# Two weight quarters split ahead of each turn and used together, and the output projection ended token tile by token tile, in a two-model kernel on one core

## The chip, the cores and the metric

The kernel runs on one core of one Trainium2 chip. The metric is the device time of one execution in microseconds (us), the median over several runs. The engines are named as in the profile: PE is TensorE (matmuls; PEld its weight loads), ACT is ScalarE, DVE is VectorE, POOL is GpSimd, SP issues the weight transfers.

## The reference

Two models run one after the other on 256 tokens of width 1024. The change touches only the second, whose four blocks are

```python
def second_block(x, c, positions, ada_w, ada_b, norm_g, ffn_w1, ffn_w2, ...):
    cond = jax.nn.silu(c)
    for i in range(DEPTH_2):                       # 4 blocks
        mod = cond @ ada_w[i] + ada_b[i]
        sh_a, sc_a, g_a, sh_f, sc_f, g_f = jnp.split(mod, 6, axis=-1)
        h = modulate_2(rms_norm_2(x, norm_g[i, 0]), sh_a, sc_a)
        # i % 3: 0 latent attention (mla), 1 stick-breaking attention, 2 retention
        y = mixer(h, ...)                          # ends in "@ w_out"
        x = x + g_a[:, None, :] * rms_norm_2(y, norm_g[i, 1])
        h = modulate_2(rms_norm_2(x, norm_g[i, 2]), sh_f, sc_f)
        y = jnp.square(jax.nn.relu(h @ ffn_w1[i])) @ ffn_w2[i]   # hidden width 4096
        x = x + g_f[:, None, :] * rms_norm_2(y, norm_g[i, 3])
    return x
```

All of it is float32, and the kernel keeps nearly that accuracy by splitting operands (below).

## The kernel before

**Weights and splits.** Weights stream from memory by SP transfers of 2 MB into a ring of seven slots. A quarter of a slot is 128 partitions by 1024 values. Each quarter is split into a high part, an ACT cast to a shorter type (`hi_act`, L887, in the mixers; `ffn_hi`, L2538, into one of the four buffers of `w_hi`), and a low part, a DVE subtraction (`lo_dve`, L891; `ffn_lo`, L3262) that is written back into the ring. The activations `u` have a high and a low part too. Each product of a weight with an activation is made of three matmuls: high by high, high by low, low by high. All four mixers and the feed-forward network (FFN) work so, and each engine runs a fixed program of its own, with semaphores between them.

**A block** of the second model has two turns. At a turn the whole token row has to be known before the next products can start:

- *Mixer to FFN.* The output projection (`split_pe` with kind "tokens", L939) fills four PSUM banks, one for each half of the 1024 outputs and each tile of 128 tokens. Its quarters 0 to 3 (0 to 7 in retention) belong to the first half, the rest to the second; each quarter gives six matmuls to tile 0 and then six to tile 1. When a bank is full, ACT squares it (L973) for the norm and DVE scales it (L1048); a small logarithm and exponential on ACT (L981, L984) give the norm's factor; DVE adds the result to the residual `hT` (L1056); ACT squares `hT` again (L973); DVE and ACT scale by the second norm's factor (L1064, L1003); PE transposes (`turn_pe`, L1121); ACT applies the modulation chunk by chunk, eight chunks of 128 features (L1159), and DVE and ACT cast and subtract to make `u` in two parts (L1180, L1169, L1189). FFN products (L2104; in block 3, which is `PAIRED`, L2097 and L2100) start with chunk 0.
- *FFN to the next block's mixer.* The FFN runs four passes of sixteen quarters, of which 0 to 7 go up (a quarter is 24 matmuls of 256 columns) and 8 to 15 go down (L2080, 12 matmuls of 512 columns each). The last four down quarters of the last pass are done in three pieces: both halves of token tile 0, then each half of tile 1. Four matmuls by zeros close the banks (L2125). `down_act` and `down_dve` then run the same chain of norms.

**Around the turns.** In the FFN of blocks 0, 1 and 2 DVE also computes the next block's modulation, as dot products of `ada` rows in the ring with `cond_row`, a row that PE makes by eight transposes (`cond_row_pe`, L1130) at the block's mixer-to-FFN turn and that ACT copies from PSUM (L1195). Four matmuls by zeros open the down banks (L2068) ahead of the FFN's first product. The first weight quarter of the FFN is split after the chain of norms (ACT L2538, DVE L3262), quarter 1 after `u` has been made. In blocks 1 and 2 the same holds for the mixer's first quarter (ACT L887, DVE L891).

Of the kernel before, what the change touches and what calls it, by code (L numbers as in the profile page):

```python
# [254 lines left out]
def block_program(nc, a, out, LAST=8):  # L255

    with ExitStack() as ctx:
# [81 lines left out]
        mla_slots = [region_r(f"mla_w{i}", W + 5376 + 1024 * i, [KC, P]) for i in range(4)]  # L339
        st_in_slots = [region_r(f"st_in_w{i}", W + 10240 + 1024 * i, [KC, P]) for i in range(4)]  # L340
        st_out_slots = [region_r(f"st_out_w{i}", W + 4096 + 1024 * i, [KC, P]) for i in range(4)]
        rt_in_slots = [region_r("rt_in_w", W + 13824, [KC, P])] + half_slots
        rt_out_slots = half_slots + [region_r("rt_out_w", W, [KC, P])]
# [220 lines left out]
        PAIRED = (3,)  # L564
        for i, kind in enumerate(KINDS[:max(0, LAST - 4)]):
# [42 lines left out]
            fills(p + "gp", [6, 7, 6, 7])  # L608
            fills(p + "fnorm", [4, 5, 6, 7])

            more = i in DOTS
            if more:
                fills(p + "cb", [0, 1])
# [10 lines left out]
            fu = fills(p + "up", [4, 5, 6, 7] * 2 if i in PAIRED else [4, 5] * 4, 4)  # L624
# [22 lines left out]
        cond_row = region(W + 2048, [D])  # L647
# [215 lines left out]
        def split_act(act, names, evacuate, first=0):  # L863
# [11 lines left out]
            for q in qs[first:]:  # L875
                if q.before is not None:
                    q.before.used.wait(act)
                hi_act(act, q)
                if q.before is not None:
                    close(q.before)  # L880
            for q in qs:
                if id(q) not in ahead:
                    close(q)
# [10 lines left out]
        def split_dve(dve, names, closed=None, first=0, between=None):  # L894
# [12 lines left out]
            for n, q in enumerate(qs):  # L907
# [4 lines left out]
                if between and n in between:  # L912
                    between[n]()
            for q in qs:
# [3 lines left out]
        def split_pe(pe, name, hi=None, lo=None, chunks=None, between=None):  # L918
# [4 lines left out]
            for at, q in enumerate(plan[name + "_quarters"]):  # L923
                w_lo = q.part(ring_lo)
                if between and at in between:
                    between[at]()
                pe.wait_ge(S("dense_lo"), q.at)
                if q.kind == "tokens":
                    for t in range(TC):
                        f = plan[name][q.at_fill + t]  # L930
                        if q.first:
                            f.open(pe)
                        for k in range(2):
                            kk = q.chunk + k
                            ts = slice(t * P, (t + 1) * P)
                            low = w_lo[:, 4 * k:4 * k + 4, :]
# [2475 lines left out]
```

## Time and profile before

| | |
|---|---|
| median of 3 runs | 2847.11 us (2846.53 to 2851.85) |
| the profiled execution | 2844.24 us, of which its span is 2842.4 us |
| granted TensorE clock, mean | 0.978 of full speed |
| PE busy | 2555.1 us, 90% of the span |
| DVE, ACT, POOL busy | 1369.6, 985.5, 26.2 us |

The first model takes roughly the first half of the span and is bound by its weight transfers; the second model is bound by PE, and PE's idle time in it is short and lies at the turns. Busy time is an average over all stages, so a turn has to be read at its own place in the timeline.

### The profile page before, as it was taken

What the parts mean: (1) busy time and instruction counts of PE and PEld (TensorE: products, weight loads), DVE (VectorE), ACT (ScalarE), POOL (GpSimd) and SP (SyncE); (2) the same over time, 40 slices, a digit from 0 to 9 for tenths busy, and PEclk for the clock granted to TensorE, in tenths of its full rate; (3) what the DMA queues carried; (4) which work ended last, traced back from release to release, by engine and by line L of the source; (5) the groups of instructions that cost most, each with busy time, mean ns of one, the idle gap of its engine ahead of it and who ended that gap; (6) DMA issues with size and microseconds to landing.
All of it is one profiled execution on the core that took longest, in us unless ns stands there. A gap on an engine that the chain in (4) does not pass through costs nothing.

```text
span 2842.4 us, 34239 instructions
## 1 busy us (share of the span) xinstructions
PE 2555.1 (90%) x13036; PEld 1703.5 (60%) x13036; DVE 1369.6 (48%) x2348; ACT 985.5 (35%) x1810; POOL 26.2 (1%) x47
## 2 busy tenths in 40 slices
PE   7998987777899889877789899999999999999999
PEld 4656422222465633222245799878989988875787
DVE  3885100002276420000035788577777368855676
ACT  4224110110212320000014645555554456544543
POOL 0000000000000000000000000000000000000000
PEclk9999999999999999999999999999999999999999
DMA  8892799999954479999981586517866437851242
GB/s 351 335 374 101 317 428 429 428 429 428 402 207 183 179 295 428 429 428 428 429 374 64 206 326 247 231 60 282 315 260 248 149 139 283 339 204 78 89 179 101
DMA packets 59493, 796.14 MB, mean 280 GB/s; under 512 B 8636, under 2 KB 9916, under 8 KB 10748
## 3 DMA queue, kind: packets, MB, share of 16 engines
q1 hardware_dynamic: 55664, 790.13, 68.1%
q10 hardware_dynamic: 3724, 4.59, 0.5%
q8 instruction: 68, 1.11, 0.2%
q14 instruction: 37, 0.30, 0.0%
HBM read 793.64 MB, written 1.05 MB: 280 GB/s over the span
## 4 chain that ended last, share of the span: by engine, by line
PE 70%; DMA 21%; DVE 4%; ACT 3%; issue 2%; ACTq 0%; POOL 0%; SPq 0%; DVEq 0%; POOLq 0%
PE banks L2080 12%; DMA ring<-in_t_up 10%; PE banks L2104 9%; DMA ring<-in_t_gate 7%; PE banks L939 6%; PE banks L1537 6%; PE banks L954 5%; DMA ring<-in_t_down 4%; PE banks L1600 4%; PE banks L1555 3%; PE banks L2097 2%; PE banks L1645 2%; PE banks L702 1%; PE banks L1404 1%; PE banks L1871 1%
## 5 line engine op out<-in xcount | busy, mean ns | idle before, releaser
L1537 PE MATMUL banks<-ring,arena 128*64 128x512 f32 x1920 | 433.0, 596 | 104.5 <-DMA ring<-in_t_up 53.1
L2746 DVE TENSOR_TENSOR arena<-arena,banks 128x512 f32<-128x512 f32 x32 | 22.0, 688 | 780.7 <-PE banks L1537 780.7
L3262 DVE TENSOR_TENSOR ring_lo<-ring,w_hi 128x1024 fp32r<-128x1024 f32 x256 | 313.4, 1225 | 136.1 <-ACT w_hi L2538 133.9
L2538 ACT CAST w_hi<-ring 128x1024 fp32r<-128x1024 f32 x256 | 268.4, 1055 | 315.1 <-PE banks L2080 166.5
L1537 PEld LDWEIGHTS banks<-ring,arena 128*64 128x64 f32 x1920 | 138.0, 137 | 396.1 <-issue 268.8
L2104 PE MATMUL banks<-u_pair,w_hi 128*128 128x256 f32 x1536 | 279.0, 284 | 6.9 <-DVE u_pair L1189 3.6
L2212 ACT COPY arena<-banks 32x512 f32 x96 | 55.3, 576 | 588.4 <-PE banks L1555 587.6
L2104 PEld LDWEIGHTS banks<-u_pair,w_hi 128*128 128x128 f32 x1536 | 240.0, 192 | 11.0 <-issue 9.3
L1555 PE MATMUL banks<-ring,arena 128*64 128x512 f32 x896 | 210.9, 618 | 26.4 <-DVE arena L2748 17.9
L2104 PE MATMUL banks<-u_pair,ring_lo 128*128 128x256 f32 x768 | 217.4, 283 | 0.0
L2080 PE MATMUL banks<-w_hi,ffn_h_hi 128*128 128x512 f32 x512 | 201.1, 393 | 0.0
L2080 PE MATMUL banks<-ring_lo,ffn_h_hi 128*128 128x512 f32 x512 | 199.6, 390 | 0.0
L2080 PE MATMUL banks<-w_hi,ffn_h_lo 128*128 128x512 f32 x512 | 199.4, 389 | 0.0
L3272 DVE SCALAR_TENSOR_TENSOR ring<-ring,arena 128x1024 f32<-128x1024 f32 x144 | 174.6, 1219 | 0.0
L1555 PEld LDWEIGHTS banks<-ring,arena 128*64 128x64 f32 x896 | 66.7, 141 | 152.6 <-issue 130.0
L1195 ACT COPY arena<-banks 128x256 f32<-128x256 f32 (+3 forms) x234 | 97.3, 437 | 161.2 <-PE banks L824 28.5
L2104 PEld LDWEIGHTS banks<-u_pair,ring_lo 128*128 128x128 f32 x768 | 147.4, 192 | 0.0
L954 PE MATMUL banks<-uT_r,ring_lo 128*128 128x256 f32 x384 | 110.1, 287 | 0.0
L2080 PEld LDWEIGHTS banks<-w_hi,ffn_h_lo 128*128 128x128 f32 x512 | 96.1, 188 | 20.2
L2080 PEld LDWEIGHTS banks<-w_hi,ffn_h_hi 128*128 128x128 f32 x512 | 96.2, 188 | 19.9
L2080 PEld LDWEIGHTS banks<-ring_lo,ffn_h_hi 128*128 128x128 f32 x512 | 96.2, 188 | 19.3
L2207 ACT ACTIVATE arena<-banks 128x512 f32<-128x512 f32 x32 | 19.1, 597 | 218.2 <-PE banks L1537 218.2
(404 smaller groups left out, 4244.5 us busy)
## 6 DMA issues: line engine op xcount, KB each, us to landing
ring<-in_t_ffn SPq DMA_DIRECT2D x64, 2048.0 KB, 8.1
ring<-in_t_gate SPq DMA_DIRECT2D x60, 2048.0 KB, 30.3
ring<-in_t_up SPq DMA_DIRECT2D x60, 2048.0 KB, 30.4
ring<-in_t_down SPq DMA_DIRECT2D x56, 2048.0 KB, 26.8
ring<-in_t_ada_dots SPq DMA_DIRECT2D x48, 2048.0 KB, 9.8
ring<-in_t_ada SPq DMA_DIRECT2D x24, 2048.0 KB, 17.6
ring<-in_t_ret_in SPq DMA_DIRECT2D x12, 2048.0 KB, 8.9
arena<-in_t_down SPq DMA_DIRECT2D x8, 2048.0 KB, 39.8
```

Of the source, the lines that this page charges most:

```text
L939: mm = nc.tensor.matmul(PS[:, f.bank, :], x[:, ts], w, start=(q.first and k == 0 and step == 0), stop=(q.last and k == 1 and step == 2))
L954: mm = nc.tensor.matmul(PS[:, f.bank, 0:N], w, x, start=(k == 0 and step == 0), stop=(k == KC - 1 and step == 2))
L1195: nc.scalar.copy(dst, src).then_inc(f.free.sem, 1)
L1537: mm = nc.tensor.matmul(PS[64 * h:64 * h + 64, f.bank, :], x_cur[:, b, k, :], wview(u, 4)[:, k % 4, h * 512:(h + 1) * 512], start=(k == 0) ...
L1555: mm = nc.tensor.matmul(PS[64 * h:64 * h + 64, fd.bank, :], x_actT[:, b, fc % 4, (fc // 4) * 64:(fc // 4) * 64 + 64], wview(un[4 + fc // 4 ...
L1600: mm = nc.tensor.matmul(PS[:, fs[n].bank, :], w, x[:, k, :], start=(k == 0 and step == 0), stop=(k == KC - 1 and step == 2))
L1645: mm = nc.tensor.matmul(PS[:, fs[m].bank, :], w, x[:, k % 4, :], start=(k == 0 and step == 0), stop=(k == KC - 1 and step == 2))
L2080: mm = nc.tensor.matmul(PS[:, down[2 * half + t].bank, :], x[:, t * P:(t + 1) * P], w[:, m, :], start=False, stop=False, skip_group_check= ...
L2104: mm = nc.tensor.matmul(PS[:, f.bank, 0:N], w[:, q, :], x[:, q, :], start=(q == 0 and x is u_hi and w is hi), stop=(q == KC - 1 and w is lo))
L2538: nc.scalar.copy(w_hi[:, n % 4], w).then_inc(S("ffn_w_hi"), 1)
L3262: TT(w_lo, w, w_hi[:, n % 4].bitcast(F32), ALU.subtract).then_inc(S("ffn_w_lo"), 1)
L3272: STT(w, w, 1.0, cond_row, ALU.mult, ALU.mult, accum_out=dots[:, n:n + 1]).then_inc(S("dot"), 1)
```

## The change

Five things change, all in the second model.

1. **Early splits.** Quarters 0 and 1 of each block's FFN are split during the last part of the output projection (`late`, `beside`), and quarters 0 and 1 of the mixers of blocks 1 and 2 in the FFN-to-mixer turn (`next_weights`), where ACT first waits for all dot products. Weight buffers of the mixers move in memory so that `w_hi[0]`, `w_hi[1]` and the scaled rows are free by then. In the loops over passes both quarters are split at the end of a pass.
2. **Two quarters together.** Where an `u` is used for the first time, PE takes chunk k of quarter 0 and then chunk k of quarter 1, in two banks, instead of all of quarter 0 and then all of quarter 1. This is so in the mixers of all blocks that start from `u` in this way (stick-breaking, retention) and in every one of the four FFN passes. The up products rotate over four banks in all blocks.
3. **Tile by tile.** The last four quarters of the output projection (three in retention) are done for token tile 0 and then for tile 1, and tile 0's norms are finished first (`post_act`, `post_dve`).
4. **The condition row** is kept in a free half of `hT`, made in blocks 0 and 2 only, and its transposes and copies move into the output projection. The dot products read it as a view of four rows of 256.
5. **Smaller moves.** The four opening zero matmuls go between the transposes of the two token tiles; the four closing ones of each FFN are gone, and the last real product closes its bank; the down chain does tile 0's second norm before the last tile; the dot products' places among the quarters shift by one.

The core of the diff:

```diff
-        mla_slots = [region_r(f"mla_w{i}", W + 5376 + 1024 * i, [KC, P]) for i in range(4)]
+        mla_slots = [region_r(f"mla_w{i}", at, [KC, P]) for i, at in enumerate((10240, 11264, 12288, 15616))]
...
+        COND = (0, 2)
...
-            fu = fills(p + "up", [4, 5, 6, 7] * 2 if i in PAIRED else [4, 5] * 4, 4)
+            fu = fills(p + "up", [4, 5, 6, 7] * 2, 4)
...
-        def split_pe(pe, name, hi=None, lo=None, chunks=None, between=None):
+        def split_pe(pe, name, hi=None, lo=None, chunks=None, between=None, by_tile=0):
...
+                for t in range(TC):
+                    for at in range(len(qs) - by_tile, len(qs)):
+                        if t == 0:
+                            ready(at)
+                        tile_products(qs[at], t)
+                return
+            together = 2 if chunks is not None else 0
+            for k in range(KC if together else 0):
+                pe.wait_ge(S("u_split"), chunks + k + 1)
+                for at in range(together):
+                    if k == 0:
+                        ready(at)
+                        plan[name][qs[at].at_fill].open(pe)
+                    row_products(qs[at], k)
...
+        def post_act(act, c, m, f):
+
+            half, t = m // 2, m % 2
+            y_act(act, c, f, half, t, ahead=-t)
+            if half:
+                h_square(act, c, 0, t)
+                h_square(act, c, 1, t)
+                rms_act(act, c, 16, t, ahead=1 - t)
+            if m == 3:
+                hs_act(act, c, "fnorm")
...
+        def post_dve(dve, c, i, m, f, name):
+
+            y_dve(dve, c, i, 0, f, m // 2, m % 2)
+            if m >= 2:
+                tile_dve(dve, c, name, m % 2, "fnorm")
...
+                before(1)
+                hs_dve(dve, c, "norm", 0)
             y_dve(dve, c, i, 1, tok_fill(name, 1, 1), 1, 1)
-            rms_wait(dve, c)
-            h_dve(dve, name, 0, 1)
-            h_dve(dve, name, 1, 1)
-            if norm:
-                hs_dve(dve, c, "norm", 0)
-                square_wait(dve, c)
-                half_dve(16, 1)
-                c["tok_sq"] += 1
-                hs_dve(dve, c, "norm", 1)
-
-        def turn_pe(pe, c, name):
+            tile_dve(dve, c, name, 1, "norm" if norm else None)
+
+        def turn_pe(pe, c, name, mid=None):
...
+                        for step, (w, x) in enumerate(((lo, h_hi), (hi, h_hi), (hi, h_lo))):
+                            mm = nc.tensor.matmul(PS[:, f.bank, :], x[:, t * P:(t + 1) * P], w[:, m, :],
+                                                  start=False, stop=last and step == 2, skip_group_check=True)
...
                 def pass_pe(it, upto):
 
-                    for n in range(upto):
+                    for q in range(KC):
+                        pe.wait_ge(S("u_split"), split_at + q + 1)
+                        for n in range(2):
+                            if q == 0:
+                                pe.wait_ge(S("ffn_w_lo"), 64 * i + n + 1 + it * 16)
+                                fu[n].open(pe, it)
+                            up_pe(n, q)
+                    for n in range(2, upto):
...
-                    for half, t in pieces:
-                        f = down[2 * half + t]
-                        nc.tensor.matmul(PS[:, f.bank, :], zeros_bf[:, :], zero_row, start=False, stop=True,
-                                         skip_group_check=True).then_inc(f.full.sem, 1)
...
+                def rows_and_weights():
+                    if i in COND:
+                        for half, f in enumerate(plan[p + "cb"]):
+                            copy_act(act, f, cond_rows[i][:, 2 * half:2 * half + 2, :], two(PS[:, f.bank, :]))
+                    if kind != "ret":
+                        ffn_hi(i, 0, 0)
+                        ffn_hi(i, 1, 0)
...
+                def next_weights():
+                    qs = plan.get(f"b{i + 1}_qk_quarters", ())[0:2]
+                    if qs and i in DOTS:
+                        act.wait_ge(S("dot"), 48 * (i + 1))
+                    for q in qs:
+                        hi_act(act, q)
...
-            DOT_STEPS = (1, 2, 3, 4, 6, 8, 10, 12, 13, 14, 15)
+            DOT_STEPS = (2, 3, 4, 5, 6, 8, 10, 12, 13, 14, 15)
```

How the order of the instructions moves is shown at three places. The first is ACT at the end of block 1's output projection: `st_out_w` are the projection's high parts, `banks` is PSUM, `w_hi` the FFN's high parts. Before, from the last cast of the projection to the modulation of the chunks:

```order
L887 CAST st_out_w3_83<-ring 128x1024
L973 ACTIVATE arena,stat8<-banks 128x512 x3
...
L973 ACTIVATE arena,stat8<-banks 128x512
...
L973 ACTIVATE arena,stat8<-hT 128x512 x2
...
L1003 ACTIVATE arena<-hT,stat8 128x512
L1195 COPY arena<-banks 128x512 x2
L2538 CAST w_hi_88<-ring 128x1024
L1159 ACTIVATE arena<-banks,MOD,AM 128x256 x8
```

And after:

```order
L893 CAST st_out_w3_83<-ring 128x1024
L1007 ACTIVATE arena,stat8<-banks 128x512 x2
L2581 CAST w_hi_87<-ring 128x1024 x2
L1007 ACTIVATE arena,stat8<-banks 128x512
...
L1007 ACTIVATE arena,stat8<-hT 128x512 x2
...
L1007 ACTIVATE arena,stat8<-banks 128x512
...
L1037 ACTIVATE arena<-hT,stat8 128x512
L1194 ACTIVATE arena<-banks,MOD,AM 128x256 x8
```

The copies of the condition row are gone from here, both casts of FFN weights stand ahead of the third bank's square, and tile 0's squares of `hT` stand ahead of the last bank's.

The second place is PE from there into the FFN: `uT_r` and `st_o_lo` are the parts of the mixer's output, `base` the unit matrix of the transposes, `u_pair` the FFN's `u`. Before:

```order
L939 MATMUL banks<-st_out_w3_83,st_o_lo_104 128x512
L1130 MATMUL banks<-base,cond 128x128 x8
L1121 MATMUL banks<-base,arena 128x128 x16
L2068 MATMUL banks<-zeros_bf 128x512 x4
...
L2104 MATMUL banks<-u_pair_89,w_hi_88 128x256 x2
L2104 MATMUL banks<-u_pair_89,ring_lo1_50 128x256
```

And after:

```order
L949 MATMUL banks<-st_out_w3_83,st_o_lo_103 128x512
L1156 MATMUL banks<-base,arena 128x128 x8
L2102 MATMUL banks<-zeros_bf 128x512 x4
L1156 MATMUL banks<-base,arena 128x128 x8
...
L2139 MATMUL banks<-u_pair_88,w_hi_87 128x256 x2
L2139 MATMUL banks<-u_pair_88,ring_lo1_50 128x256
```

The transposes of the condition row are gone from this block, and the opening zero matmuls stand between the transposes of tile 0 and those of tile 1.

The third place is DVE in the turn from block 1's FFN to block 2's mixer: `MOD` and `GP` are the next block's modulation and gains, and the `ring_lo1_50` rows are the low parts of the mixer's first weight quarters. Before:

```order
L3301 COPY MOD<-small 128x12
L1048 TENSOR_TENSOR arena<-banks,arena 128x512
...
L2627 TENSOR_TENSOR GP<-MOD,V 128x8
L3307 TENSOR_SCALAR small<-small 128x1
L1041 TENSOR_SCALAR stat8<-stat8 128x1
L1048 TENSOR_TENSOR arena<-banks,arena 128x512
L1056 SCALAR_TENSOR_TENSOR hT<-arena,stat8,hT 128x2x256 x2
L1064 TENSOR_SCALAR arena<-hT,stat8 128x512 x2
L1041 TENSOR_SCALAR stat8<-stat8 128x1
L1064 TENSOR_SCALAR arena<-hT,stat8 128x512
L891 TENSOR_TENSOR ring_lo1_50<-ring,rt_in_w_84 128x8x128
```

And after:

```order
L3357 COPY MOD<-small 128x12
L897 TENSOR_TENSOR ring_lo1_50<-ring,hT_r_57 128x8x128
L1086 TENSOR_TENSOR arena<-banks,arena 128x512
...
L3363 TENSOR_SCALAR small<-small 128x1
L1079 TENSOR_SCALAR stat8<-stat8 128x1
L897 TENSOR_TENSOR ring_lo1_50<-ring,hT_r_57 128x8x128
L1102 TENSOR_SCALAR arena<-hT,stat8 128x512 x2
L1086 TENSOR_TENSOR arena<-banks,arena 128x512
L1094 SCALAR_TENSOR_TENSOR hT<-arena,stat8,hT 128x2x256 x2
L1079 TENSOR_SCALAR stat8<-stat8 128x1
L1102 TENSOR_SCALAR arena<-hT,stat8 128x512
```

Both low parts now stand inside the chain of norms, and tile 0's scaling stands ahead of the last bank's.

## Rows read from the trace of the kernel before

**Rows 1.** The page: the chain that ended last, by engine.

```profile
PE 70%; DMA 21%; DVE 4%; ACT 3%; issue 2%; ACTq 0%; POOL 0%; SPq 0%; DVEq 0%; POOLq 0%
```

**Rows 2.** The chain of waits: start and length in us, engine, what, line.

```profile
1793.05 48.12 PE banks L954 x384
1915.89 0.87 PE banks L1141 x8
1968.25 21.79 PE banks L2080 x96
1990.04 23.03 PE banks L2104 x192
```

**Rows 3.** Timeline of ACT, block 1, mixer to FFN: start, length.

```profile
1933.15 0.60 ACT L973 ACTIVATE arena<-banks 128x512 f32<-128x512 f32 x1
...
1939.89 1.06 ACT L2538 CAST w_hi<-ring 128x1024 fp32r<-128x1024 f32 x1
1940.83 3.76 ACT L1159 ACTIVATE arena<-banks,MOD,AM 128x256 f32<-128x256 f32 x8
```

**Rows 4.** Timeline of DVE, the same turn; in brackets idle time before and releaser.

```profile
1940.98 1.23 DVE L3262 TENSOR_TENSOR ring_lo<-ring,w_hi 128x1024 fp32r<-128x1024 f32 x1 [2.17 <-ACT w_hi L2538]
1942.12 0.49 DVE L1180 CAST u_pair<-arena 128x256 fp32r<-128x256 f32 x2
1942.52 0.42 DVE L1189 TENSOR_TENSOR u_pair<-arena,u_pair 128x256 fp32r<-128x256 f32 x1
```

**Rows 5.** Timeline of PE, the same turn.

```profile
1937.01 3.73 PE L1121 MATMUL banks<-base,arena 128*128 128x128 f32 x16 [3.03 <-DVE arena L1064]
...
1943.09 0.48 PE L2104 MATMUL banks<-u_pair,w_hi 128*128 128x256 f32 x2 [1.48 <-DVE u_pair L1189]
...
1947.84 0.50 PE L2104 MATMUL banks<-u_pair,w_hi 128*128 128x256 f32 x2 [1.09 <-DVE ring_lo L3262]
```

**Rows 6.** Timelines of ACT and PE, block 3, mixer to FFN.

```profile
2647.61 0.60 ACT L973 ACTIVATE arena<-banks 128x512 f32<-128x512 f32 x1
...
2661.33 0.49 PE L2097 MATMUL banks<-u_pair,w_hi 128*128 128x512 f32 x1 [1.11 <-DVE ring_lo L3262]
```

**Rows 7.** Timelines of DVE and ACT, turn from block 0's FFN to block 1.

```profile
1777.82 0.17 DVE L3301 COPY MOD<-small 128x12 f32<-128x12 f32 x1
...
1785.04 0.60 ACT L973 ACTIVATE arena<-banks 128x512 f32<-128x512 f32 x1 [1.08 <-PE banks L2125]
1787.71 0.88 DVE L1064 TENSOR_SCALAR arena<-hT,stat 128x512 f32<-128x512 f32 x2
1789.25 0.72 ACT L1003 ACTIVATE arena<-hT,stat 128x512 f32<-128x512 f32 x1
```

**Rows 8.** Timelines of DVE, POOL and ACT, turn from block 2's FFN to block 3.

```profile
2534.63 1.65 DVE L1064 TENSOR_SCALAR arena<-hT,stat 128x512 f32<-128x512 f32 x2
2534.78 1.23 POOL L3391 MEMSET arena<- 128x1024 f32 x1 [1060.49 <-DVE hT L1056]
2536.94 0.72 ACT L1003 ACTIVATE arena<-hT,stat 128x512 f32<-128x512 f32 x1
2538.27 0.56 ACT L1159 ACTIVATE arena<-banks,MOD,AM 128x256 f32<-128x256 f32 x1 [0.61 <-PE banks L1121]
```

**Rows 9.** Windows: us, busy PE PEld DVE ACT POOL, clock, DMA share, GB/s.

```profile
1937.00:1940.50 3.50, 3.49 (x16) 3.16 (x17) 0.90 (x3) 3.34 (x9) 0.00 (x0) 0.52 1.03 433
1943.00:1948.00 5.00, 3.82 (x25) 3.32 (x26) 4.51 (x12) 5.00 (x10) 0.00 (x0) 1.00 0.37 156
1789.00:1793.00 4.00, 1.84 (x12) 1.20 (x9) 2.55 (x6) 3.95 (x8) 0.00 (x0) 0.67 1.01 434
1793.00:1797.70 4.70, 4.65 (x24) 4.68 (x24) 4.21 (x12) 4.70 (x10) 0.00 (x0) 0.56 1.01 432
2539.50:2555.00 15.50, 15.50 (x67) 12.21 (x68) 1.46 (x4) 1.46 (x4) 0.00 (x0) 0.94 0.61 258
```

**Rows 10.** Timeline of DVE before block 1's second FFN pass (1990.04).

```profile
1985.80 1.23 DVE L3262 TENSOR_TENSOR ring_lo<-ring,w_hi 128x1024 fp32r<-128x1024 f32 x1 [0.31 <-ACT w_hi L2538]
```

More of the change, by code:

```diff
@@ L880, in split_act @@
                     close(q.before)
+                if beside and qs.index(q) in beside:
+                    beside[qs.index(q)]()
+            if late is not None:
+                late()
             for q in qs:
@@ L926, in split_pe @@
                     between[at]()
-                pe.wait_ge(S("dense_lo"), q.at)
-                if q.kind == "tokens":
-                    for t in range(TC):
[L930 to L936, printed above, removed]
-                            for step, (x, w) in enumerate(((hi(kk), chunk(q.slot, 4 * k, 4)), (hi(kk), low),
-                                                           (lo(kk), chunk(q.slot, 4 * k, 4)))):
-                                mm = nc.tensor.matmul(PS[:, f.bank, :], x[:, ts], w,
-                                                      start=(q.first and k == 0 and step == 0),
-                                                      stop=(q.last and k == 1 and step == 2))
-                        if q.last:
-                            mm.then_inc(f.full.sem, 1)
-                    if not q.last:
-                        mm.then_inc(q.used.sem, 1)
-                    continue
@@ L956, in split_pe, with tile_products @@
-                mm.then_inc(q.used.sem, 1)
+                pe.wait_ge(S("dense_lo"), qs[at].at)
+            def tile_products(q, t):
+                f = plan[name][q.at_fill + t]
+                w_lo = q.part(ring_lo)
+                if q.first:
+                    f.open(pe)
+                for k in range(2):
+                    kk = q.chunk + k
+                    ts = slice(t * P, (t + 1) * P)
+                    low = w_lo[:, 4 * k:4 * k + 4, :]
+                    for step, (x, w) in enumerate(((hi(kk), chunk(q.slot, 4 * k, 4)), (hi(kk), low),
+                                                   (lo(kk), chunk(q.slot, 4 * k, 4)))):
+                        mm = nc.tensor.matmul(PS[:, f.bank, :], x[:, ts], w,
+                                              start=(q.first and k == 0 and step == 0),
+                                              stop=(q.last and k == 1 and step == 2))
+                if q.last:
+                    mm.then_inc(f.full.sem, 1)
+                elif t == TC - 1:
+                    mm.then_inc(q.used.sem, 1)
@@ new lines, in row_products @@
+            def row_products(q, k):
+                f = plan[name][q.at_fill]
+                w_lo = q.part(ring_lo)
+                for step, (w, x) in enumerate(((chunk(q.slot, k), hi(k)), (chunk(q.slot, k), lo(k)),
+                                               (w_lo[:, k, :], hi(k)))):
+                    mm = nc.tensor.matmul(PS[:, f.bank, 0:N], w, x, start=(k == 0 and step == 0),
+                                          stop=(k == KC - 1 and step == 2))
+                if k == KC - 1:
+                    mm.then_inc(q.used.sem, 1)
```

222 lines of the change are left out of this document (109 added, 113 removed).

## The prediction

> **What bounds the kernel now.** I read the page first. Of the chain that ended last, PE holds 70% and transfers 21% [rows 1]; the transfers' share lies in the first model, which the change does not touch. Then the chain of waits over the second model: it is a string of long PE pieces in which matmuls follow each other at their own pace. 192 matmuls of 256 columns take 23.03 us, 0.12 each, and 96 of 512 columns take 21.79, 0.227 each [rows 2]. Nothing in this change removes such a matmul, so only the places between those pieces can pay: the turns. Last, the timelines of the turns, to see what each wait ends on.
>
> Block 1's mixer-to-FFN turn is the pattern. ACT's square of the last projection bank begins at 1933.15 [rows 3]; I call this instant E, the end of the projection. PE waits 3.03 us for the scaled rows and starts its transposes at 1937.01; its first FFN product comes at 1943.09 after 1.48 more of waiting, and quarter 1's at 1947.84, after 1.09 of waiting on quarter 1's low part [rows 5]. So E to the start of quarter 1 is 14.69 us (blocks 0 and 2 repeat it within 0.01), and its 24 matmuls take 2.88 more: 17.57 from E to the end of the first two quarters. Block 3 has no copies of the condition row: 13.72 [rows 6], and with 2.8 for its quarter 16.5.
>
> **The mixer-to-FFN turns, one by one in the new order.** After E only tile 1's second half is left, as today in the FFN-to-mixer turn: from the last square to ACT's scaling 1785.04 to 1789.25, 4.21 us [rows 7]. From that scaling to the first chunk's modulation with no weight cast between them is 2536.94 to 2538.27, 1.33 [rows 8]. From there to the first product: two chunks on ACT at 3.76 / 8 = 0.47 [rows 3], about 0.3 for the cast, and 0.57 from the low part's start (1942.52, [rows 4]) to the product (1943.09, [rows 5]): 1.8. DVE's 1.23 on a weight's low part, which today stands ahead of that cast [rows 4], and ACT's cast of 1.06 ahead of the modulation [rows 3] are gone from the path. The first product stands at E + 7.34. From then on PE takes six matmuls for each chunk, 0.72, while DVE delivers a chunk in at most 0.49 / 2 + 0.42 = 0.67 and ACT in 0.47: PE sets the pace, and the two quarters end at E + 7.34 + 16 x 0.36 = E + 13.1. The gain is 4.47 in blocks 0, 1 and 2, and 3.6 in block 3.
>
> *The clock takes part of it back.* After the 3.03 us of waiting PE ran at 0.52 of full speed from 1937.0 to 1940.5, that is at the 1.2 GHz level nearly throughout; by 1943 it had 1.00 [rows 9]. Today that low stretch falls on transposes and on waiting. In the new order tile 0's transposes come right behind the projection, PE then waits some 3 us for tile 1, and the low stretch falls on eight transposes and then on products. The nearest rows are the other turns, where products do follow that closely: 4.70 us at 0.56 costs 4.70 x 0.44 = 2.07, and 15.5 us at 0.94 costs 0.93. Bounds: nothing (the 1.00 of 1943 to 1948), and 2.07 plus 4.0 x 0.33 for the four microseconds before it, 3.4 [rows 9]. I take the mean of the two, 1.5 a turn, since the wait ahead of them is as long and PE's work as thin.
>
> *The condition row.* The row's eight transposes run today in the shadow of tile 1's norms. In blocks 0 and 2 they move between products of the projection: eight matmuls of this shape take 0.87 [rows 2], all on the path. In block 1 they are gone, without gain, since they were hidden. *Tile 0's norms* must be done by E. Tile 0's last bank is full 24 matmuls before E, 5.45 us (18, 4.08, in retention), and its chain is the 4.21 above, so it just fits; with ACT's two casts (2.1) ahead of its last square, as in all blocks but retention, it is tight, and a miss of up to 1 us would be covered, because tile 1's chain needs ACT and DVE only later. In retention I take 0.2 off.
>
> Block 0: 4.47 - 1.5 - 0.87 = 2.10. Block 1: 2.97. Block 2: 4.47 - 1.5 - 0.87 - 0.2 = 1.90. Block 3: 2.1. Together 9.1 us.
>
> **The FFN-to-mixer turns.** The four closing matmuls are gone: 4 x 0.227, so E comes 0.9 earlier. In block 0 to 1, ACT's two casts now wait for the last dot product, whose sums are copied at 1777.82 [rows 7]; two casts of 1.06 end at about 1779.9, and tile 0's squares stand behind them. DVE gets two low parts of 1.2 inside its chain; between nothing and all of the 2.4 falls into its waits there. I take a quarter, and ACT's last scaling comes at 1789.25 - 0.9 + 1.8 = 1790.2. Behind it a cast and a low part are gone (1.06 and 1.23, but today they overlap ACT's modulation), and the first product comes at 1790.2 + 1.33 + 1.8 = 1793.3 against 1793.05 today. The two errors in this working are of the size of the result: I take 0 for this turn and for block 1 to 2, which repeats it, with 1.5 either way. Today's 384 matmuls behind it take 48.12 [rows 2] where 0.12 each gives 46.1, and I leave that loss of 2 where it is. In block 2 to 3 there are no splits. E comes 0.9 earlier and tile 0's scaling leaves the end of the chain, where its two halves take 1.65 beside a memory fill on POOL of 1.23 [rows 8], against 0.88 for the same two instructions without one [rows 7]. I take 1.4. The end of the kernel gains the 0.9 of its closing matmuls. Together 2.3.
>
> The Trainium skill (page "SBUF — State Buffer", section "Who interferes with whom") says that DVE in a two-port mode and GpSimd exclude each other for whole instructions; the 1.65 beside the 1.23 agrees, and by it a scaling that runs at another time than the fill is short again.
>
> **What I cost at nothing.** The steady passes: quarter 1's low part must now be ready at the pass's start, not 2.88 later. It is done at 1987.03 [rows 10] for a pass that starts at 1990.04 [rows 2], 3.0 us to spare; beyond that each of 12 pass starts would wait. The dot products' strided row and the moved buffers lie beside PE's work in the same way. The early casts on ACT and low parts on DVE lie in the projection, where both engines have idle time; without that cover they would cost what they cost today, about 2.3 a turn.
>
> **Sum.** 9.1 + 2.3 = 11.4 us. The profiled execution of 2844.24 becomes 2832.8. It lies 2.87 below the median of the runs shown; on that median of 2847.11 the sum gives 2835.7, and this is what I predict. 0.2%, 5.7 us, is about what a measurement of this kernel can tell from no change.
>
> **Rivals.**
> *The low clock lasts longer.* Each of the four turns pays 3.4 instead of 1.5, 7.6 us in all: gain 3.8, 2843.3, no measurable change. For it: two thin stretches follow each other in the new order, and 1789 to 1797.7 shows just that. Against it: 1937 to 1940.5 was over in 3.5 us. Chance 0.15.
> *The restart finds full clock*, as the wait is filled by tile 0's transposes and the zero matmuls and so may be too short for a fall: plus 6.0, gain 17.4, 2829.7. For it: behind the shorter waits at 1943.09 and 1947.84 the clock stayed at 1.00 [rows 5, 9]. Against it: the 3.03 us wait [rows 5], which does not get shorter. Chance 0.20.
> *Slower: changing the bank costs.* In the first two quarters of all 16 passes PE now changes its PSUM bank every three matmuls, 256 times in all. From 11.4 / 256 = 44 ns a change on, the whole gain is gone; were those 16 x 5.76 us to run at the low level, 92 us would come on top, 2928. Against it: the down products (L2080) change bank after every three matmuls today and take 0.227 each [rows 2], which is full pace. Chance 0.06.
> The Trainium skill (page "TensorE: Matmul & The Clock Gate", section "A second HAM failure mode: psum-queue depth-cycling") reports a kernel that goes through its banks in every iteration and whose clock swings between the two levels. By that rule the time would go from 2835.7 toward the 2928 of this rival; the trace does not agree so far, since those down products go through four banks without a change of pace.
> *The new work lands on the path*: in both turns into blocks 1 and 2 DVE is late by 1.5 more. The gain is 8.4, 2838.7, still faster; it belongs to the likeliest case.
>
> **Chances and range.** The likeliest case, 2831 to 2840 by its own, has 0.59; the longer low clock 0.15, full clock 0.20, bank changes 0.06. Faster by over 0.2%: 0.59 + 0.20 = 0.79. Within: 0.15. Slower: 0.06. The range reaches from 2825.5, the full-clock case with 1.5 more from each of the two uncertain turns and some of the tiles' slack, to 2843.5, the case of the long low clock; beyond it lie the bank changes and the tails.
>
> **What the new profile would show.** Right: in each mixer-to-FFN turn ACT's modulation begins about 5.5 us after the last square, PE's first product 7.3 after it, with no wait on a weight's low part between the first two quarters; the clock there is below 1.00 for 3 to 4 us; the pass's 192 up matmuls still take 23.03. Wrong: first products later than E + 8.5 (tile 0's norms are late), a wait at pass starts, up products of the first two quarters slower than 0.12 at full clock, or first products of the mixers over 1 us later than today.

## Result and the profile after

The changed kernel takes 2844.01 us, the median of 20 runs (2835.41 to 2846.62), against 2852.66 for the kernel before in 20 runs of its own (2842.86 to 2858.12). The ratio is 0.9971, 95% interval 0.9962 to 0.9980: faster by 8.3 us, with 5.7 to 10.8 inside the interval (the two medians themselves lie 8.65 apart). A second comparison of the unchanged pair (experiment 2) gave 0.9980, 0.9968 to 0.9993, which is 5.7 us. The forecast was 11.4 us and 2835.7, range 2825.5 to 2843.5. The direction was right; the time lies 0.5 us outside the range.

The two profiled executions hide most of this: their spans differ by 1.2 us only. First the page of the changed kernel:

```profile
span 2841.2 us, 34177 instructions
PE 2555.5 (90%) x13012; PEld 1708.3 (60%) x13012; DVE 1366.8 (48%) x2348; ACT 987.6 (35%) x1808; POOL 26.0 (1%) x47
```

PE is as busy as before, with 24 matmuls fewer. Block 1's mixer-to-FFN turn answers to [rows 3 to 5] and [rows 9]. On ACT (start, length), the square of the last projection bank, the last scaling and the modulation:

```profile
1938.85 0.60 ACT L1007 ACTIVATE arena<-banks 128x512 f32<-128x512 f32 x1 [1.31 <-PE banks L949]
...
1943.02 0.72 ACT L1037 ACTIVATE arena<-hT,stat 128x512 f32<-128x512 f32 x1
1944.29 3.76 ACT L1194 ACTIVATE arena<-banks,MOD,AM 128x256 f32<-128x256 f32 x8 [0.55 <-PE banks L1156]
```

On PE, tile 0's transposes, the opening zero matmuls, tile 1's transposes and the first product:

```profile
1938.65 1.03 PE L1156 MATMUL banks<-base,arena 128*128 128x128 f32 x8
1939.53 1.19 PE L2102 MATMUL banks<-zeros_bf 128*128 128x512 bf16 x4
1943.56 1.97 PE L1156 MATMUL banks<-base,arena 128*128 128x128 f32 x8 [2.85 <-DVE arena L1102]
1946.20 0.79 PE L2139 MATMUL banks<-u_pair,w_hi 128*128 128x256 f32 x2 [0.67 <-DVE u_pair L1224]
```

The first product comes 7.35 us after the last square, no quarter waits for its low part any more, and tile 0 is transposed at the very end of the projection. Windows (the column ahead of the last two is the granted clock) show what PE's wait of 2.85 us does:

```profile
1942.00:1944.00 2.00, 0.44 (x2) 0.44 (x3) 0.49 (x1) 1.59 (x5) 0.00 (x0) 0.73 0.95 401
1946.00:1948.00 2.00, 1.80 (x8) 1.81 (x9) 1.91 (x7) 2.00 (x6) 0.00 (x0) 0.50 1.03 442
1948.00:1950.00 2.00, 2.00 (x13) 2.00 (x11) 1.17 (x4) 2.00 (x6) 0.00 (x0) 0.57 1.01 434
```

PE goes to the 1.2 GHz level inside the wait and stays there for the first products: 0.73 over 2 us is 1.08 us at half clock, 0.57 is 1.72, so the low stretch runs from about 1942.9 to 1949.7, 6.8 us. The chain of waits has the price, beside a later pass at full pace:

```profile
1600.90 25.08 PE banks L2139 x192
...
1791.24 48.47 PE banks L962 x384
...
1946.20 24.84 PE banks L2139 x192
...
1992.82 23.03 PE banks L2139 x192
...
2350.63 25.62 PE banks L2139 x192
```

A first pass (192 matmuls) takes 24.84 to 25.62 where a later one takes 23.03. Stretch by stretch, from the timelines, two profiles of each kernel (the second of each is that of experiments 1 and 2):

| stretch | before | after | change | forecast |
|---|---|---|---|---|
| block 0, last square to end of first up pass | 34.94, 34.96 | 32.26, 31.50 | -2.7 to -3.5 | -2.97 |
| block 1, the same | 34.94, 34.96 | 32.02, 31.99 | -2.9 | -2.97 |
| block 2, the same | 34.93, 34.96 | 32.55, 32.52 | -2.4 | -2.77 |
| block 3, last square to the kernel's last | 189.38, 189.77 | 186.44, 186.46 | -2.9 to -3.3 | -3.0 |
| rest of blocks 0 and 1, to the mixer's first product | 165.44, 165.45 | 165.42 to 165.45 | 0 | 0 |
| rest of block 2, the same | 164.90, 164.90 | 163.37, 163.39 | -1.5 | -1.4 |
| block 0's mixer | 111.16, 113.82 | 112.90, 114.45 | -0.9 to +3.3 | +0.87 |
| block 2's mixer (retention) | 206.07, 205.92 | 207.22, 207.20 | +1.2 | +0.87 |
| block 1's mixer (stick-breaking) | 140.10, 149.05 | 147.61, 140.19 | either | 0 |
| block 3's mixer | 108.18, 104.37 | 109.89, 109.82 | +1.6 to +5.5 | 0 |

In block 0's mixer the chain of waits has the 0.87 for the eight transposes of the condition row; the other differences there and in the mixers of blocks 1 and 3 are for the most part a matter of the clock level that PE happens to get in the attention (below). So the turns did what they were to do; the rest is in the mixers.

### The profile page after: what moved, and what is told of

It is laid out like the page before. It is cut to its first block, busy times and chain, and to the rows that moved or that the text cites. A ratio compares the mean times of both kernels' runs of the same rounds, so it can differ in the third digit from the quotient of the medians.

```text
span 2841.2 us, 34177 instructions
## 1 busy us (share of the span) xinstructions
PE 2555.5 (90%) x13012; PEld 1708.3 (60%) x13012; DVE 1366.8 (48%) x2348; ACT 987.6 (35%) x1808; POOL 26.0 (1%) x47
## 4 chain that ended last, share of the span: by engine, by line
PE 70%; DMA 21%; DVE 4%; ACT 3%; issue 2%; ACTq 0%; POOL 0%; DVEq 0%; SPq 0%; POOLq 0%
PE banks L2121 11%; PE banks L2139 10%; DMA ring<-in_t_up 10%; DMA ring<-in_t_gate 7%; PE banks L949 6%; PE banks L1572 6%; PE banks L962 5%; DMA ring<-in_t_down 4%; PE banks L1635 4%; PE banks L1590 3%; PE banks L2133 2%; PE banks L1680 2%; PE banks L704 1%; PE banks L1439 1%; PE banks L1906 1%
## 5 line engine op out<-in xcount | busy, mean ns | idle before, releaser
L3328 DVE SCALAR_TENSOR_TENSOR ring<-ring,hT 128x1024 f32<-128x1024 f32 x96 | 116.3, 1218 | 0.0
```

The source lines that it names most:

```text
L3328: STT(w, w, 1.0, cond_rows[i], ALU.mult, ALU.mult, accum_out=dots[:, n:n + 1]).then_inc(S("dot"), 1)
```

## Experiments

**1 and 2. Both kernels once more, unchanged.**

> The kernel before, unchanged, profiled once more. In the first profile block 1's mixer, from its first product to the square of its last projection bank, took 140.1 us (1793.05 to 1933.15) at a granted clock of 1.00 in the attention part; in the changed kernel's profile the same stretch took 147.6, with 17 us at half clock at the start of the attention. Theory A: whether that stretch falls to the low level differs from execution to execution in both kernels. Then this profile may show 140 or 147 to 148 there, and block 3's attention either way too, and the time lies anywhere from 2843 to 2858. Theory B: the change brings the low stretch. Then this profile shows 140.1 within 0.5 again and a time near 2844.

> The changed kernel, unchanged, once more. Theory A: block 1's mixer takes about 140 or about 147.5, the three mixer-to-FFN turns that can be compared directly keep 7.3 us from the last square to the first product and 24.8 to 25.6 us for the first 192 up matmuls; ratio to the kernel before 0.996 to 0.998. Theory B: 147.5 every time.

Measured: before_again ran 2850.78, after_again 2837.89 in its profiled execution and 2843.06 in the median of 12, ratio 0.9980. The two have changed places: windows over the start of block 1's attention, the kernel before first, then the changed one.

```profile
1862.00:1866.00 4.00, 3.00 (x18) 2.15 (x16) 0.05 (x1) 1.18 (x2) 0.00 (x0) 1.00 0.33 66
1866.00:1870.00 4.00, 3.30 (x10) 2.54 (x11) 3.72 (x8) 2.18 (x5) 0.00 (x0) 0.67 0.89 377
1870.00:1878.00 8.00, 8.00 (x24) 6.28 (x24) 5.83 (x12) 4.29 (x8) 0.00 (x0) 0.50 0.72 304
1878.00:1884.00 6.00, 6.00 (x18) 4.15 (x17) 3.32 (x8) 2.99 (x6) 0.00 (x0) 0.50 0.00 0
```

```profile
1864.00:1868.00 4.00, 2.68 (x16) 2.10 (x16) 2.26 (x5) 1.53 (x4) 0.00 (x0) 1.00 0.86 283
1868.00:1876.00 8.00, 7.59 (x41) 6.08 (x40) 7.79 (x17) 5.82 (x11) 0.00 (x0) 1.00 0.90 384
1876.00:1882.00 6.00, 6.00 (x32) 4.49 (x31) 5.83 (x13) 4.02 (x8) 0.00 (x0) 1.00 0.01 3
```

The program at this place is the same in both, and so are PE's first two waits, 0.87 and 0.69 us; PE's rows of before_again and after_again:

```profile
1866.56 0.70 PE L1957 MATMUL banks<-arena 64*128 64x256 f32 x2 [0.69 <-DVE arena L3158]
...
1867.62 1.22 PE L1957 MATMUL banks<-arena 64*128 64x256 f32 x2
```

```profile
1866.11 0.70 PE L1993 MATMUL banks<-arena 64*128 64x256 f32 x2 [0.68 <-DVE arena L3215]
...
1867.17 0.70 PE L1993 MATMUL banks<-arena 64*128 64x256 f32 x2
```

After the same waits the same pair of matmuls takes 1.22 us in one and 0.70 in the other, and then some 20 us go by at the low level in before_again and at full clock in after_again (17 at the low level in the first profile of the changed kernel). Theory A holds: this stretch, 7.5 to 9 us of it, is drawn anew in each execution of either kernel. Theory B has fallen. The profile from which the forecast was worked out had drawn the full clock there, the first profile of the changed kernel the low one.

**3. The waits at the start of block 1's attention filled.**

```diff
+                plan[p + "v"][0].free.wait(pe)
+                warm(pe, plan[p + "v"][0].bank, 4)
                 for f in plan[p + "qk"][-4:] + plan[p + "v"][-2:]:
                     f.free.wait(pe)
                 for s in range(16 + 6):
+                    warm(pe, plan[p + "v"][0].bank, {2: 3, 3: 2}.get(s, 0))
```

`warm` issues that many matmuls by zeros into a free bank.

> The changed kernel with nine more matmuls by zeros into a free PSUM bank in the three short waits at the start of block 1's attention (4 ahead of it, 3 before the third and 2 before the fourth step). Nothing else changes. Theory A, with the low level set off by those waits: the clock stays at 1.00 through the attention, block 1's mixer takes 140 to 141 in every profile, and the median falls by 5 to 7 us against the changed kernel, to a ratio of about 0.995. Rival: the low stretch does not come from those waits. Then it takes 147.5 to 149 as often as before and the median is that of the changed kernel or up to 2 us more.

Measured: 2838.70, the median of 8 (2833.54 to 2840.72), ratio 0.9957 (0.9943 to 0.9972), 4.4 us under after_again. The clock over the same place, and after it:

```profile
1866.00:1870.00 4.00, 4.00 (x22) 2.16 (x21) 2.13 (x4) 1.53 (x3) 0.00 (x0) 1.00 0.78 250
1870.00:1874.00 4.00, 3.91 (x21) 3.14 (x21) 3.75 (x9) 2.92 (x7) 0.00 (x0) 1.00 1.01 428
1874.00:1882.00 8.00, 8.00 (x43) 6.11 (x42) 7.76 (x18) 5.55 (x10) 0.00 (x0) 1.00 0.44 188
```

Block 1's mixer took 140.97. One such profile could be luck, but all profiles of this document agree: with these waits filled (experiments 3 and 8 to 11) the mixer took 138.32 to 140.97 in five executions of five; with them unfilled it took 140.10 to 140.28 in three executions and 146 us or more, with the low stretch, in the five others. The low stretch does come from those waits. The gain is a little under the 5 to 7 expected.

**4. The wait of the mixer-to-FFN turns filled.**

```diff
-                turn_pe(pe, c, f"b{i}_fnorm", lambda: ffn_open(i))
+                def opened():
+                    ffn_open(i)
+                    warm(pe, plan[f"b{i}_down"][3].bank, 11)
+
+                turn_pe(pe, c, f"b{i}_fnorm", opened)
+                warm(pe, plan[f"b{i}_down"][3].bank, 5)
```

> The changed kernel with 11 more matmuls by zeros in each mixer-to-FFN turn behind the four opening ones, in PE's wait of 2.85 us for token tile 1, and 5 behind tile 1's transposes. Theory: the low clock after that wait is what the first pass loses; without the wait the 192 up matmuls of a first pass take 23.0 to 23.5 instead of 24.8 to 25.6, the first product stays at 7.3 us from the last square, and the median falls by 6 to 8 us against the changed kernel. Rival: the loss is not from the wait; the first pass keeps 24.8 to 25.6, and the median stays or rises by up to 2.

Measured: 2832.95, the median of 6 (2825.61 to 2837.76), ratio 0.9946 (0.9928 to 0.9964), 10.1 under after_again. PE in block 1's turn, and the pass behind it by the chain of waits:

```profile
1931.43 2.54 PE L1876 MATMUL banks<-zeros_bf 128*128 128x512 bf16 x11
1934.45 1.09 PE L1156 MATMUL banks<-base,arena 128*128 128x128 f32 x8 [0.48 <-DVE arena L1102]
```

```profile
1936.84 23.29 PE banks L2145 x192
```

The transposes take 1.09 instead of 1.97, the first product comes at 7.1 us, and the pass takes 23.29 instead of 24.84. By the timelines the low clock had cost the four first passes 1.79, 1.55, 2.31 and 1.87 us, 7.5 in all (7.0 in the profile of after_again), and it came from this wait: filling it gives the whole of it back, and up to 0.25 a turn of chain besides. That accounts for 7 to 8 of the 10.1 us; the rest, above the 6 to 8 expected, is not explained by the turns, and these six runs spread over 12 us.

**5. Quarters one after the other** (on top of experiment 4).

```diff
-                    for q in range(KC):
-                        pe.wait_ge(S("u_split"), split_at + q + 1)
-                        for n in range(2):
+                    for n in range(2):
+                        for q in range(KC):
+                            pe.wait_ge(S("u_split"), split_at + q + 1)
```

(and the same in `split_pe`.)

> The kernel with the filled waits at the mixer-to-FFN turns (label e_turn_warm), and the first two quarters used one after the other again instead of chunk by chunk together; they are still split ahead. At full clock DVE hands out a chunk every 0.54 us, PE needs 0.36 for a chunk of one quarter, so quarter 0 takes 8 x 0.54 = 4.3 instead of 2.9. Theory: the first pass's up part takes 24.3 to 24.7 us instead of 23.13, 1.4 a turn; the later passes keep 23.03, with or without a bank change every three matmuls. Rival (bank changes cost): later passes get shorter than 23.03, and the first pass gains that too.

Measured: one profile, of 2838.01 us. First passes 23.99 in blocks 0 to 2 by the timeline, against 23.13 with the quarters together: 0.86 a turn, less than the 1.4 expected, because PE gets through the eight chunks of quarter 0 in 3.83 us in block 1, 0.48 each and not 0.54. In block 3, whose products are paired, it is 23.60 against 22.29, 1.31. The later passes take 23.03 in both. So using two quarters together is worth 0.86 us a turn at full clock in blocks 0 to 2, and changing the bank every three matmuls costs nothing that these rows show.

**6. Without the order by tiles** (on top of experiment 4: `by_tile=0` in all projections).

> The kernel with the filled waits, and the last quarters of the output projections not done tile by tile: tile 0's last bank is full 1.36 us before the projection's end instead of 5.45 (4.08). Theory: tile 0's chain of some 4.2 us is then late by 2.8, ACT and DVE take tile 1 up behind it, and the first FFN product comes 9.5 to 10.5 us after the last projection matmul's end instead of some 7.3; all four turns together lose 9 to 12 us. Rival: the two chains interleave and it costs under 1 us a turn.

Measured: one profile, of 2858.08 us. ACT in block 1's turn: tile 0's square, tile 1's, the last scaling. Below it the projection's last product on PE.

```profile
1944.70 0.60 ACT L1007 ACTIVATE arena<-banks 128x512 f32<-128x512 f32 x1 [5.42 <-PE banks L949]
...
1948.74 0.58 ACT L1007 ACTIVATE arena<-banks 128x512 f32<-128x512 f32 x1
...
1953.08 0.72 ACT L1037 ACTIVATE arena<-hT,stat 128x512 f32<-128x512 f32 x1
```

```profile
1945.63 0.39 PE L949 MATMUL banks<-st_out_w,st_o_lo 128*128 128x512 f32 x1
```

Tile 1's bank is full at 1945.9 and ACT squares it at 1948.74, behind the whole of tile 0's chain. From the last projection product's end to the first FFN product 11.4 to 12.8 us, against 7.3 to 7.5 in experiment 4: 4 to 5.3 a turn and 18 in all, above the 9.5 to 10.5 and the 9 to 12 expected. This is not what the order by tiles is worth against the kernel before. ACT and DVE still finish tile 0's whole chain here before they take up tile 1; in the kernel before they take the two tiles by turns, and its last scaling comes 5.17 us after the last square (1933.15 [rows 3]):

```profile
1938.32 0.72 ACT L1003 ACTIVATE arena<-hT,stat 128x512 f32<-128x512 f32 x1
```

In the changed kernel it comes 4.17 after it (1943.02, above). Against the kernel before, the projection's order and the chain's order together gain 1.0 us a turn; the 4 to 5.3 are the price of one without the other.

**7. Late splits** (on top of experiment 4: `ffn_hi` and `ffn_lo` of quarters 0 and 1 moved behind the chain of norms).

> The kernel with the filled waits, and the FFN's quarters 0 and 1 split after the chain of norms and ahead of the modulation, instead of during the output projection. Two casts on ACT (2.0) and two low parts on DVE (2.4) then stand on the path. Theory: the first product comes at 9.2 to 9.8 us after the last square instead of 7.1, 2.1 to 2.7 a turn. Rival: the splits were hidden behind the chain anyway, under 0.5 a turn.

Measured: one profile, of 2847.62 us. ACT and DVE in block 1's turn:

```profile
1947.02 0.72 ACT L1037 ACTIVATE arena<-hT,stat 128x512 f32<-128x512 f32 x1
1947.64 1.98 ACT L2592 CAST w_hi<-ring 128x1024 fp32r<-128x1024 f32 x2
1949.53 3.74 ACT L1194 ACTIVATE arena<-banks,MOD,AM 128x256 f32<-128x256 f32 x8
```

```profile
1948.71 2.36 DVE L3328 TENSOR_TENSOR ring_lo<-ring,w_hi 128x1024 fp32r<-128x1024 f32 x2 [1.20 <-ACT w_hi L2592]
```

The modulation waits for the casts, the activations' casts for the low parts, and the first product comes at 9.18 to 9.32 us instead of 7.1: 2.1 a turn, as expected. In blocks 1 and 2 the first pass then takes 24.6 instead of 23.1, though the 16 matmuls by zeros are in place: PE now waits 2.30 us behind them, its clock falls, and the late splits cost 3.6 to 3.7 there.

**8 and 9. The attention's waits filled in both kernels.** As in experiment 3, and with 3 and 4 matmuls by zeros at the end of the attention in blocks 0, 1 and 3 and 4 ahead of it in blocks 0 and 3.

> The kernel before, with matmuls by zeros in PE's waits at the start and the end of the attention in blocks 0, 1 and 3, and nothing else changed: its turns are those of the kernel before. With the clock kept up there, block 1's mixer should take 138 to 141 us in the profile, the median 2840 to 2845, and the runs should spread less than the 16 us they spread now. Together with after_attn it says what the change is worth where the attention's clock is the same on both sides.

> The changed kernel with the same filled waits in the attention, and none at the turns. Theory: the change is worth what the turns show in the trace, 3.0 + 2.95 + 2.4 + 3.0 in the four mixer-to-FFN turns with the closing matmuls, 1.5 in the turn from block 2 to 3, less 0.87 in block 0 and 1.2 in block 2 before the projection's end: 10.8 us, so the median lies 9.5 to 12 us under before_attn's. Rival: something else in the change costs 2 to 4 us that the turns do not show, and the difference is 6 to 8.5, as between the two kernels as they are.

Measured: 2840.73, the median of 5 (2837.77 to 2845.78), ratio to the kernel before 0.9955 (0.9941 to 0.9969), and 2834.24, of 5 (2833.18 to 2835.68), ratio 0.9933 (0.9919 to 0.9946). The difference is 6.5, inside the rival's 6 to 8.5 and not the theory's 9.5 to 12. By the two profiles the turns gave 12.8 us, as the theory has it before its two deductions; but block 0's mixer took 3.45 us more, 0.87 of it the condition row, and block 3's 1.96 more. In block 0 it is at least in part chance: the stretch of 29.6 to 32.3 us from its first query products (L1871 in the kernel before) to the attention has low clock in twelve of the thirteen profiles, of either kernel, and before_attn is the one without (1.00, against 0.94 in after_attn). In block 3 the first 64 matmuls behind the turn, by the chain of waits, before and after (first profiles):

```profile
2539.45 15.08 PE banks L1849 x64
```

```profile
2539.47 16.25 PE banks L1884 x64
```

The first product comes 1.5 us earlier behind block 2, and 1.2 of it is paid back, because the low clock of this turn now ends later behind the first product, by the granted clock of the last windows with low clock, before and after:

```profile
2541.00:2542.00 1.00, 1.00 (x6) 0.83 (x5) 0.00 (x0) 0.00 (x0) 0.00 (x0) 0.86 0.95 410
```

```profile
2543.00:2545.00 2.00, 2.00 (x9) 1.75 (x8) 0.00 (x0) 0.00 (x0) 0.00 (x0) 0.84 1.10 466
```

That is to about 2541.3 and to about 2543.6, with the first product at 2539.4 in both, and 2.3 us more at half clock are the 1.2. Then the start of block 3's attention, before_attn and after_attn:

```profile
2582.00:2602.00 20.00, 19.08 (x73) 10.40 (x72) 13.09 (x47) 9.71 (x33) 0.00 (x0) 1.00 0.00 1
```

```profile
2586.00:2602.00 16.00, 15.93 (x59) 10.50 (x59) 9.79 (x40) 7.67 (x31) 0.00 (x0) 0.79 0.00 1
```

The step loop of this attention took 23.3 us in all three profiles of kernels with the old turns (in two of them a low stretch of 1.6 us lay ahead of it instead) and 26.0 to 27.1 in the four of kernels with the new turns unfilled. That it is a property of the new turns is not shown, and other profiles speak against a fixed one: experiments 4 to 7 have the same unfilled turn into block 3, and three of them took 23.3 to 23.4 and one 27.0; the next two kernels are the same at this place, and one has 26.0, the other 23.3; and in before_again, with the old turns, block 0's attention, the same program, took 3.7 us longer than in before, at a clock of 0.85 instead of 1.00.

**10 and 11. Filled in more places.** e_best fills the waits of experiments 3, 4 and 9 and those of the FFN-to-mixer turns; the last kernel moves one low part in it:

```diff
-                before(1)
                 hs_dve(dve, c, "norm", 0)
...
             tile_dve(dve, c, name, 1, "norm" if norm else None)
+            if norm:
+                before(1)
```

> The kernel with filled waits in more places: the mixer-to-FFN turns (as in e_turn_warm), the FFN-to-mixer turns of blocks 1 to 3 (8 matmuls by zeros ahead of tile 0's transposes, 11 between the tiles, 2 behind), the start of block 1's attention (as in e_stick_warm), and the start and the end of the attention in blocks 0, 1 and 3. Theory: the low clock behind each wait goes, 2.3 us in each of two FFN-to-mixer turns (384 matmuls in 46.1 to 46.4 instead of 48.4), about 1 in the third, up to 7 at the attention in most executions; the median falls 8 to 14 us below e_turn_warm's 2833, to a ratio of 0.989 to 0.992, and the spread of the runs shrinks below 6 us. Rival: the clock falls elsewhere instead, and the median stays within 4 us of e_turn_warm's.

> e_best with one move: in the turns into blocks 1 and 2 the low part of the mixer's quarter 1 is done behind the last scaling instead of ahead of tile 0's scaling, in a DVE wait of 1.19 us. Theory: DVE is the late one in that chain, the last bank's scaling comes 0.75 us earlier and so does the first product: 8.3 to 8.6 us behind the last down product instead of 9.16, 1.2 to 1.5 us in all. Rival: the first cast is held up by as much, and the first product stays at 9.1 to 9.2.

Measured: e_best 2815.94, the median of 4 (2814.96 to 2819.42), ratio 0.9886 (0.9864 to 0.9909); the last kernel 2816.10, of 4 (2815.61 to 2817.24), ratio 0.9868 (0.9853 to 0.9883). Both fall more than the 8 to 14 expected under 2833, and the runs, four of each, spread over 4.5 and 1.6 us. The 384 matmuls behind block 0's turn in e_best, which took 48.47:

```profile
1788.18 46.34 PE banks L962 x384
```

In the last kernel DVE's low part lies in the wait behind its last scaling, and PE's first product follows:

```profile
1783.54 0.49 DVE L1102 TENSOR_SCALAR arena<-hT,stat 128x512 f32<-128x512 f32 x1 [1.13 <-ACT stat L1018]
1783.94 1.22 DVE L897 TENSOR_TENSOR ring_lo<-ring,st_in_w 128x1024 fp32r<-128x1024 f32 x1
1785.21 0.29 DVE L1216 CAST uT_r<-arena 128x256 fp32r<-128x256 f32 x1
```

```profile
1786.35 0.50 PE L962 MATMUL banks<-uT_r,st_in_w 128*128 128x256 f32 x2 [0.75 <-DVE uT_r L1225]
```

The first product comes 8.71 us behind the last down product instead of 9.16, 0.45 a turn and less than the 0.55 to 0.85 expected; that size is below what the medians tell apart.

## Why the prediction missed, step by step

**The base and the gain.** Two steps failed. The first is "on that median of 2847.11 the sum gives 2835.7". The three runs shown had a median 5.5 us below that of 20. The kernel's runs spread over 15 us, in large part because PE's waits in the attention bring the low clock in one execution and not in the next, 6 to 10 us in block 1 alone. The account of the profile before has PE's idle time at the turns only; these waits are in neither it nor the sum. The profile had drawn the full clock there (1863 to 1908 at 1.00), so its own time of 2844.24 was near the lower end too. The range took in the unknowns of the change and nothing of this draw, which moves both kernels.

The second step is the gain of 11.4 itself. Of the 8.3 us by which 2835.7 is too low, 5.55 are the base and 2.75 the gain: taken from 2852.66, the same sum gives 2841.3, still 2.7 under the measured time. In the comparison of experiment 2 the kernel before had a median of 2847.97 (19 runs), within 1 us of the base that was used, and there the gain alone fell short, 5.7 by the ratio. The terms that the runs show to be wrong are the 1.4 of the turn into block 3, of which 0.3 is left, and the 6 for the clock in the four turns, which came to 7.0 to 7.5; what else is missing is open (below).

**The turns were right.** E + 7.34 for the first product was measured as 7.34, 7.35, 7.10 and 7.10 in the four turns. The pattern of [rows 5], 14.69 us to the second quarter, is gone with its wait for the low part. At full clock block 1's stretch from the last square to the end of the first up pass would be 7.35 + 23.13 = 30.48 instead of 34.94; the gain of 4.46 is the 4.47 of the forecast. It divides into 1.00 up to the last scaling, 1.59 from there to the first product and 1.87 behind it. Experiments 5 to 7 each take one part out of the finished kernel (4 to 5.3 us a turn, 2.1 and 0.86) and can't be added up to it.

**The clock** was somewhat under-sized: 1.5 a turn forecast, 1.3 to 2.3 found, by experiment 4; 7.0 to 7.5 in all instead of 6. The reading of [rows 9] held in this, that PE falls to the low level in the 3 us wait and that products now stand where transposes stood. But the low stretch lasted 6.8 us in block 1 and not the 3 to 4 that the forecast gives as its sign. So the longer low clock of the first rival did come, though not at its price of 3.4 a turn: the wait and the transposes take up 3.3 us of it before the first product. The other rival's full clock came only where the wait was filled.

**The condition row** cost its 0.87 as forecast, in block 2 with some 0.3 more ahead of the last square. Tile 0's norms came in time in blocks 0, 1 and 3.

**FFN to mixer.** The 0 for the turns into blocks 1 and 2 was right (165.44 and 165.43). For block 2 to 3 the first product came 1.5 earlier, but the term of 1.4 stopped at that product: 1.2 was paid back at the low clock in the 64 matmuls behind it (experiments 8 and 9). The memory fill on POOL [rows 8] now runs from 2535.61, behind tile 0's scaling, which on DVE takes

```profile
2532.74 0.88 DVE L1102 TENSOR_SCALAR arena<-hT,stat 128x512 f32<-128x512 f32 x2 [0.60 <-ACT stat L1018]
```

for what took 1.65 beside the fill. That agrees with the rule cited from the Trainium skill (page "SBUF — State Buffer", section "Who interferes with whom").

**Bank changes** cost nothing: 23.03 in every later pass of blocks 0 to 2, with them and, in experiment 5, without. The clock swung where PE waited, and in these passes PE has no idle time. The prediction names the Trainium skill's page "TensorE: Matmul & The Clock Gate", section "A second HAM failure mode: psum-queue depth-cycling", beside that rival; the swing told there did not appear in these passes.

**Still open.** The turns' gains less their costs come to 9 to 10 us in the traces; the two comparisons of medians gave 8.3 (5.7 to 10.8) and 5.7 (2.0 to 9.1), and experiments 8 and 9 gave 6.5. What takes the difference is not shown. Block 3's attention may be part of it: its long step loop came in five of the eight profiles with the new turn into it unfilled and in none of three with the old one. Whether the new turns bring it more often would take more profiles than were made.

## What to carry to other kernels

When an engine chain is shortened, look at what the clock does in the wait that is left: here PE fell to the low level in a wait of 2.85 us, and the products after it paid 1.3 to 2.3 us a turn; 16 matmuls by zeros into a free bank, 11 of them in that wait, gave it back. Before a sum is set against a time, compare the profile's own stretches with a second profile: a stretch that differs by 8 us between two executions of one kernel belongs in the range, and in the base. When a change has two parts that need each other, as the order of the projection and the order of the norms here, an experiment that takes out one of them prices a kernel that never was; what the pair is worth is read against the kernel before.

## What the runs showed of the hardware

At the same place in the same program, two waits of 0.87 and 0.69 us, less than 1 us of work apart, were followed by 17 to 20 us at half clock in one profile of each kernel and by none in the other. Filling the waits of the second model raised the mean granted clock from 0.973 to 0.988 (experiment 10), at the price of 165 more matmuls; the runs spread over 4.5 and 1.6 us in four runs each, against 11 us in the 20 of the changed kernel.
